# Hybrid decoder layer on 8 cores: order of the first loads, places of the gate matmuls and of three evictions, and the gate bias spread by TensorE instead of by DMA

## The chip, the cores and the metric

The program runs on all 8 cores of one Trainium2 chip, two dies of four cores each. The cores share nothing and never talk to each other: every core computes 64 of the 512 token rows of the output and redoes what those rows need of the others. The metric is the device time of the slowest core in microseconds (us), median of several executions.

Engines by the names of the profile: PE is TensorE's matmul, PEld its weight load, DVE VectorE, ACT ScalarE, POOL GpSimd, SP SyncE, which here does nothing but issue DMAs.

## The reference

For x of 512 tokens by 2048:

```python
h = rms_norm(x, norm_g)
q, k, v, g_attn, xr, g_lru, m_attn, m_lru = split(h @ w_in)      # 2048 x (6*1024 + 2*2048)
ya = moba_attention(rms_norm(q), rms_norm(k), v) * silu(g_attn)  # 8 heads of 128
xc = causal_depthwise_conv(xr, conv_w, conv_b)                   # 4 taps, 1024 channels
r, i = sigmoid(xc @ w_r + b_r), sigmoid(xc @ w_i + b_i)          # block diagonal, 8 blocks of 128
a = exp(-8 * r * softplus(-lambda));  h_t = a*h_{t-1} + sqrt(1-a*a)*(i*xc)
yb = h * silu(g_lru)
merged = sigmoid(m_attn) * (ya @ w_up_attn) + sigmoid(m_lru) * (yb @ w_up_lru)
x1 = x + merged @ w_out
pg = sigmoid(rms_norm(x1, ple_norm_g) @ w_ple_gate + b_ple_gate) # the gate bias is b_ple_gate, 2048 long
out = x1 + (p @ w_ple) * pg
```

All inputs and outputs are float32. Two key blocks of 256 and top 3 make the attention plain causal attention over the 512 tokens.

## The kernel before

**Slabs.** Every weight matrix is cut into slabs of 128 x 1024 float32 (512 KB). `SLABS` (lines 68 to 104) lists all 268 in the order in which TensorE uses them; w below is a slab's number. A *unit* slab is half the contraction of one head of xr or of k, over all 512 tokens: its float32 weights are split into a high and a low fp32r part (`split_hi` on ScalarE, L815, `split_lo` on VectorE, L982), and TensorE does 24 matmuls of 512 columns, three for each of 8 chunks of the contraction (L641 to L643). Three buffers hold split slabs. A *group* slab belongs to a projection of the core's own 64 tokens: two float32 matmuls (L651), which the profile records as four. Between the unit slabs lie group slabs: gl (LRU gate), q, ml, ga, ma and then ub. After the last unit come eight *rows* slabs with sixteen *v* slabs (attention's values), and then the tail: the rest of ub, ua, out, ple and gate, all group slabs.

**Loads.** SyncE walks `LOADS` (lines 123 to 141) in order and issues one DMA for each load, into one of 13 stage buffers and, later on, into memory that has come free. Before each issue it waits until the buffer's last content was used: `slab_used`, which counts slabs that TensorE has finished, for a group slab, or the split for a unit slab (`wait_freed`, L476). x arrives transposed in eight x slabs of two chunks each. They go before everything else, in this order (lines 125 and 126):

```python
first = ([("w", 0), ("x", 0), ("w", 1)] + [("x", i) for i in range(1, XT_SLABS // 2)] + [("w", 2), ("w", 3)]
         + [("x", i) for i in range(XT_SLABS // 2, XT_SLABS)])
```

Each x chunk is split as well: `x_hi` (ScalarE, L822) and `x_lo` (VectorE, L989). Slabs 0 and 1 (heads 0 and 1 of xr) need x slabs 0 to 3; slabs 2 and 3 need x slabs 4 to 7. ScalarE also squares each x slab (L827) and VectorE adds the squares up (L998).

**The steps.** What is no slab is a step. `make_steps` (L246) puts each step behind a slab, by a table of planned times: `DONE_US[w]` is the planned end of slab w, `when(us)` the first slab that ends at that time or up to 0.6 us before. Every engine walks the same list slab by slab and does its own part of each step, in that order, so a step that waits holds up all behind it on that engine.

**The LRU chain.** `CHAIN_US[u]` is the planned start of head u's chain: `xr_take` at 0 (eviction and four convolution taps, VectorE, L1047 and L1056), `xc_split` at +5 (ScalarE L907, then GpSimd L617, which make the high and the low part of the convolved xr), `gates` at +11 (six matmuls on TensorE, L759 to L761), `decay` at +12 (ScalarE L916 to L921: two sigmoids, exp, tanh; GpSimd L621), and after the next head's start `lru_root`, `lru_sqrt` (L928) and `scan` (L1068).

**The takes.** When a group's last slab is done, step `take` evicts its accumulator: at once, behind the slab e that ends the group (L285). For gl that is ScalarE L879 with VectorE L1085; for q ScalarE L889, then squares, a square root (L891) and three small VectorE operations (L1094 to L1101); for ml ScalarE L882.

**The gate bias** is wanted in the layout of the output, each half of the 128 partitions holding another 1024 of the 2048 numbers in each of its 64 rows. SyncE loads it so, behind the first v slab, by two DMAs that repeat 4 KB for 64 partitions each (L557), after the core's own x rows (L555) and a wait for the last attention scores (L554), since both lie where the keys were. It is used in the last evictions (L1122).

Of the kernel before, what the change touches and what calls it, by code (L numbers as in the profile page):

```python
# [16 lines left out]
P = 128  # L17
SEQ = 512
OWN = SEQ // CORES
# [7 lines left out]
PC = PLE // P  # L27
# [95 lines left out]
def make_loads():  # L123

    first = ([("w", 0), ("x", 0), ("w", 1)] + [("x", i) for i in range(1, XT_SLABS // 2)] + [("w", 2), ("w", 3)]
             + [("x", i) for i in range(XT_SLABS // 2, XT_SLABS)])
    loads = [(item,) for item in first + [("w", w) for w in range(4, PAIRS_FROM)]]
    loads += [(("w", w), ("w", w + 1)) for w in range(PAIRS_FROM, ROWS_AT[0], 2)]
    for i in range(0, XT_SLABS, 2):
        loads.append((("w", ROWS_AT[i]), ("w", ROWS_AT[i + 1])))  # L130
        for k in range(0, 4, 2):
            v = PAIR * (i - 1) + k
            if v >= 0:
                loads.append((("w", V_AT[v]), ("w", V_AT[v + 1])))
    last = NW - 2 - (NW - V_AT[KC - 2]) % 2
    loads += [(("w", w), ("w", w + 1)) for w in range(V_AT[KC - 2], last, 2)] + [(("w", w),) for w in range(last, NW)]
    return loads
# [108 lines left out]
def make_steps():  # L246
# [13 lines left out]
    for u, (kind, h) in enumerate(UNITS):  # L260
        e = UNIT_END[u]
        if kind == "xr":
# [4 lines left out]
            at_us(us + 11, "gates", u)  # L267
# [15 lines left out]
    for g, (kind, c) in enumerate(GROUPS):  # L283
        e = GROUP_END[g]
        at(e, "take", g)  # L285
# [6 lines left out]
        if kind == "out":  # L292
            at(later(e, 3), "x1_turn", c)
            if c == 1:
                at(later(e, 5), "x1_sum")
    at(YB_AT, "mask")
# [22 lines left out]
def layer(nc, w_slabs, w_pairs, x_rows, xT, x_own_in, pT_own, cols_in, bias_in, w_gates_in, valid_in, out):  # L319
    ctx = ExitStack()  # L320
    with ctx:
# [78 lines left out]
        mask = valid  # L400
        q_own = sb("q_own", [P, HEADS, OWN])
# [34 lines left out]
        def slot(item):  # L436
# [30 lines left out]
            sem(n) for n in ("merge_ready", "x1_squared", "x1_summed", "x1_rooted", "x1_inv"))  # L467
        z_sig, out_ready, stored = sem("z_sig"), sem("out_ready"), sem("stored")
# [44 lines left out]
        def _(sy):  # L513
            sy.dma_start(cols[:, :], cols_in).then_inc(cols_loaded, 16)
            for i, load in enumerate(LOADS):
# [37 lines left out]
                if (what, n) == ("w", V_AT[0]):  # L553
                    sy.wait_ge(scored, QUAD)  # L554
                    sy.dma_start(x1[:, :, :], x_own_in).then_inc(x1_loaded, 16)  # L555
                    for a in range(2):
                        sy.dma_start(gate_bias[a * OWN:(a + 1) * OWN, :, :], bias_in[a].partition_broadcast(OWN))\  # L557
                            .then_inc(bias_loaded, 16)
# [74 lines left out]
        def _(pe):  # L633
# [62 lines left out]
            for w in range(len(STEPS)):  # L696
# [40 lines left out]
                for name, n in STEPS[w]:  # L737
# [60 lines left out]
                    if name == "x1_turn":  # L798
                        wait_taken(pe, GROUP_OF["out", n])
                        turn(name, n, x1[:, n, :])  # L800
                    if name == "x1_sum":

                        pe.wait_ge(x1_squared, 2)
# [5 lines left out]
        def _(sc):  # L809
# [34 lines left out]
            x_hi(0)  # L844
            split_hi(1)
            for i in range(1, XT_SLABS // 2):
                x_hi(i)
            split_hi(2)
            x_square(0)
            x_square(1)  # L850
            x_hi(XT_SLABS // 2)
            split_hi(3)
            for i in range(XT_SLABS // 2 + 1, XT_SLABS):
                x_hi(i)
            for i in range(2, XT_SLABS):
                x_square(i)
            for w in range(len(STEPS)):
                for name, n in STEPS[w]:
# [103 lines left out]
                    if name == "px_keep":  # L962
# [5 lines left out]
                        if n >= 4:  # L968
                            sc.wait_ge(slab_used, V_AT[n - 4] + 1)
                        sc.activation(px[:, n % 4, :], main[n % 3][:, :], ACT.Identity,  # L970
                                      scale=cols[:, C_NORM + n:C_NORM + n + 1]).then_inc(px_ready, 1)
                    if name == "x1_sum":
# [5 lines left out]
        def _(dve):  # L978
# [35 lines left out]
            split_lo(1)  # L1014
# [4 lines left out]
            for i in range(2, XT_SLABS):  # L1019
                if i == XT_SLABS // 2:  # L1020
                    split_lo(2)
                    x_add(1)
                if i == XT_SLABS // 2 + 1:
                    split_lo(3)
                x_lo(i)
# [6 lines left out]
            for w in range(len(STEPS)):  # L1032
                for name, n in STEPS[w]:
# [47 lines left out]
                    if name == "take":  # L1081
# [36 lines left out]
                        if kind == "gate":  # L1118
                            dve.wait_ge(slab_used, GROUP_END[n] + 1)
                            dve.wait_ge(x1_inv, 1)  # L1120
                            dve.wait_ge(bias_loaded, 32)
# [28 lines left out]
                    if name == "exp":  # L1150
# [3 lines left out]
                                                 in1=rstd[:, :], op0=ALU.mult, op1=ALU.mult).then_inc(probs_ready, 1)  # L1154
                    if name == "probs_keep":
# [18 lines left out]
def build_program():  # L1174
    nc = bass.Bass("TRN2", target_bir_lowering=False)

    def dram(name, shape, kind="ExternalInput"):
# [5 lines left out]
          dram("pT_own", [P, PC, OWN]), dram("cols_in", [P, NCOLS]), dram("bias_in", [2, 1, 2, SEQ]),  # L1183
# [60 lines left out]
```

## Time and profile before

| | us |
|---|---|
| median of 3 runs | 504.19 (504.19 to 504.82) |
| the profiled execution | 503.94 |
| its span on the slowest core (core 6) | 502.4 |
| spans of the 8 cores | 499.7 to 502.4 |
| PE busy | 469.9 (94%) |
| DVE, ACT, POOL busy | 186.5, 183.1, 50.3 |
| DMA | 148.14 MB, mean 295 GB/s |

How to read it: the profiled execution's time is 1.54 us over its longest span. The span is counted from a core's first instruction to its last. The profile shows core 6 where nothing else is said. PEclk is the clock granted to TensorE as a share of 2.4 GHz; "DMA share" is the mean busy share of the 16 DMA engines. Times within rows are us from the span's start; "mean ns" and "idle" stand where a view has them.

### The profile page before, as it was taken

How to read it: one execution, taken by the hardware profiler on the slowest of the kernel's cores; microseconds unless marked ns; L12 is line 12 of the kernel's file. 1: busy time of each engine (PE TensorE's matmuls, PEld its weight loads, DVE VectorE, ACT ScalarE, POOL GpSimd, SP SyncE). 2: the span in 40 equal slices, each digit the busy share in tenths (PEclk: the TensorE clock that was granted, in tenths of full speed). 3: DMA queues.
4: the chain of work that ended last, by engine and by line, in shares of the span. 5: the costliest groups of instructions: out<-in, count | busy, mean ns of one | idle time of the engine just before them, and what ended most of it. 6: DMA issues, size and time to landing. Idle time of an engine off the chain costs nothing.

```text
span 502.4 us, 6504 instructions; the slowest of 8 cores (499.7 to 502.4 us)
## 1 busy us (share of the span) xinstructions
PE 469.9 (94%) x2205; PEld 271.1 (54%) x2205; DVE 186.5 (37%) x213; ACT 183.1 (36%) x232; POOL 50.3 (10%) x65
## 2 busy tenths in 40 slices
PE   1999999899989999999999999999999999999654
PEld 1786566465656556556656656437888733333111
DVE  3895663775396733422342015281110011010001
ACT  3963366838656671150250022352331100002100
POOL 1660131213122220000000000000000000000000
PEclk9989999999999999999999999999999999899999
DMA  7999998789769879989879999999999999999994
GB/s 196 337 284 342 309 294 263 218 254 271 224 176 302 292 221 314 339 254 299 287 209 298 277 292 344 347 310 350 346 334 346 336 346 336 335 350 339 349 333 145
DMA packets 33600, 148.14 MB, mean 295 GB/s; under 512 B 3872, under 2 KB 5024, under 8 KB 26144
## 3 DMA queue, kind: packets, MB, share of 16 engines
q1 hardware_dynamic: 32560, 146.80, 90.1%
q10 hardware_dynamic: 1008, 0.92, 0.6%
q8 instruction: 19, 0.31, 0.2%
q14 instruction: 13, 0.11, 0.1%
HBM read 147.18 MB, written 0.52 MB: 294 GB/s over the span
## 4 chain that ended last, share of the span: by engine, by line
PE 73%; SPq 9%; DMA 8%; ACT 4%; issue 3%; DVE 2%; POOL 1%; ACTq 0%; DVEq 0%; POOLq 0%
PE bank L651 24%; PE bank L641 11%; PE bank L642 10%; PE bank L643 10%; SPq L548 9%; DMA stages<-w_slabs 6%; PE bank L664 3%; PE bank L677 3%; PE bank L665 3%; PE bank L666 3%; DMA stages<-xT 2%; PE bank L692 1%; PE bank L759 1%; ACT L920 1%; ACT L916 1%
## 5 line engine op out<-in xcount | busy, mean ns | idle before, releaser
L641 PE MATMUL bank<-act,w_hl 128*128 128x512 f32 x256 | 105.6, 413 | 11.5 <-DVE act L989 11.5
L642 PE MATMUL bank<-act,w_hl 128*128 128x512 f32 x256 | 102.0, 398 | 0.0
L643 PE MATMUL bank<-act,w_hl 128*128 128x512 f32 x256 | 101.6, 397 | 0.0
L651 PE MATMUL bank<-stages,x_own 128*64 128x512 f32 x396 | 92.5, 600 | 0.0
L641 PEld LDWEIGHTS bank<-act,w_hl 128*128 128x128 f32 x256 | 49.2, 192 | 43.8 <-issue 34.3
L982 DVE TENSOR_TENSOR w_hl<-stages,w_hl 128x1024 fp32r<-128x1024 f32 x37 | 47.1, 1283 | 53.7 <-ACT w_hl L815 53.6
L643 PEld LDWEIGHTS bank<-act,w_hl 128*128 128x128 f32 x256 | 49.4, 193 | 10.8
L642 PEld LDWEIGHTS bank<-act,w_hl 128*128 128x128 f32 x256 | 49.4, 193 | 9.5 <-issue 0.2
L651 PEld LDWEIGHTS bank<-stages,x_own 128*64 128x64 f32 x396 | 25.6, 136 | 49.1 <-issue 49.1
L815 ACT CAST w_hl<-stages 128x1024 fp32r<-128x1024 f32 x37 | 38.1, 1038 | 29.1 <-DMA stages<-w_slabs 15.1
L1056 DVE SCALAR_TENSOR_TENSOR xc<-xr_pad,cols,xc 128x512 f32<-128x512 f32 x32 | 26.2, 820 | 3.9 <-DVE xr_pad L1047 1.4
L970 ACT ACTIVATE px<-bank,cols 128x512 f32<-128x512 f32 x16 | 11.0, 687 | 44.1 <-PE bank L666 44.1
L664 PE MATMUL bank<-probsT_hi,w_hl 128*128 128x512 f32 x64 | 25.7, 402 | 0.0
L665 PE MATMUL bank<-probsT_lo,w_hl 128*128 128x512 f32 x64 | 25.0, 390 | 0.0
L666 PE MATMUL bank<-probsT_hi,w_hl 128*128 128x512 f32 x64 | 24.9, 390 | 0.0
L916 ACT ACT_TABLE_LOAD x8 | 10.3, 1283 | 31.7 <-PE bank L761 24.1
L1139 DVE TENSOR_TENSOR k_area<-bank,rstd 128x512 f32<-128x512 f32 x8 | 5.5, 690 | 42.8 <-PE bank L643 42.8
L933 ACT ACTIVATE k_area<-k_area 128x512 f32<-128x512 f32 x8 | 5.0, 630 | 44.5 <-DVE k_area L1139 44.5
L1143 DVE RECIPROCAL s_own<-s_own 128x512 f32<-128x512 f32 x4 | 13.4, 3353 | 11.9 <-ACT s_own L940 11.9
L651 PE MATMUL bank<-stages,y_own 128*64 128x512 f32 x68 | 16.4, 617 | 0.8 <-ACT y_own L951 0.8
L621 POOL TENSOR_TENSOR scratch<-scratch,xc 128x512 f32<-128x512 f32 x8 | 10.3, 1288 | 66.7 <-ACT scratch L917 66.7
L617 POOL TENSOR_TENSOR parts<-xc,parts 128x512 fp32r<-128x512 f32 x8 | 12.4, 1548 | 34.2 <-ACT parts L907 34.2
(202 smaller groups left out, 501.5 us busy)
## 6 DMA issues: line engine op xcount, KB each, us to landing
stages<-w_slabs SPq DMA_DIRECT2D x132, 512.0 KB, 7.7
stages<-w_pairs SPq DMA_DIRECT2D x21, 1024.0 KB, 26.1
late_stages<-w_pairs SPq DMA_DIRECT2D x11, 1024.0 KB, 22.3
lru_stages<-w_pairs SPq DMA_DIRECT2D x7, 1024.0 KB, 23.2
ring_stages<-w_pairs SPq DMA_DIRECT2D x6, 1024.0 KB, 24.0
lru_stages<-w_slabs SPq DMA_DIRECT2D x10, 512.0 KB, 7.8
stages<-xT SPq DMA_DIRECT2D x8, 512.0 KB, 12.8
late_stages<-w_slabs SPq DMA_DIRECT2D x8, 512.0 KB, 10.4
```

Source lines behind the costliest of these rows:

```text
L548: sy.dma_start(slots_at(load[0], len(load)), src).then_inc(loaded[LOAD_SLOT[i]], 16)
L641: pe.matmul(dst, hi, act[:, k, 0, :], start=k == 0, stop=False)
L642: pe.matmul(dst, hi, act[:, k, 1, :], start=False, stop=False)
L643: mm = pe.matmul(dst, lo, act[:, k, 0, :], start=False, stop=k == KC - 1)
L651: mm = pe.matmul(dst[a * OWN:(a + 1) * OWN, :], own, slab[:, a * SEQ:(a + 1) * SEQ], start=k == 0, stop=last)
L664: pe.matmul(dst, w_hi[:, split, part], probsT_hi[:, t, :], start=t == 0, stop=False)
L665: pe.matmul(dst, w_hi[:, split, part], probsT_lo[:, t, :], start=False, stop=False)
L666: mm = pe.matmul(dst, w_lo[:, split, part], probsT_hi[:, t, :], start=False, stop=t == TT - 1)
L815: sc.copy(w_hi[:, at % SPLITS, :], slot(("w", w))).then_inc(w_hi_ready, 1)
L916: sc.activation(r_s, pk_r[:, :], ACT.Sigmoid, bias=b[0]).then_inc(r_ready, 1)
L982: dve.tensor_tensor(w_lo[:, at % SPLITS, :], slot(("w", w)), w_hi[:, at % SPLITS, :].bitcast(F32), ALU.subtract).then_inc(w_split, 1)
L1056: dve.scalar_tensor_tensor(out=xc, in0=xr_pad[:, k + 1:k + 1 + SEQ], scalar=tap, in1=xc, op0=ALU.mult, op1=ALU.add).then_inc(conv_done, 1)
```

## The change

1. The order of the first loads is w0, x0, x1, x2, x3, w1, x4, x5, w2, x6, x7, w3. The splits on ScalarE and VectorE are ordered to match.
2. `gates` of a head is put behind the first slab whose planned end is at least CHAIN + 8.5, where it was the first that ends at CHAIN + 10.4 or later. By the planned times it moves for seven of the eight heads: head 1 from behind slab 22 to behind 20, head 2 from 27 to 26, head 3 from 36 to 35, head 4 from 42 to 41, head 5 from 50 to 49, head 6 from 57 to 55, head 7 from 67 to 65. Slabs 22, 36 and 50 are unit slabs. `decay` and all else stays.
3. `take` of the groups gl, q and the first of ml moves to a later point between two steps of a chain: gl from behind slab 23 to behind 26 (after `lru_sqrt`, `scan` and the next split), q from 43 to 46 (right after `lru_sqrt`), ml from 63 to 65.
4. The bias is loaded as 4 rows of 2 KB, behind the load that holds the first ua slab and after a wait for the last softmax. VectorE makes a 4 x 256 selection matrix out of the identity (one copy), TensorE multiplies it with the four rows, two float32 matmuls of 512 columns with a contraction of 4, behind slabs 220 and 224 of the `out` projection, and ScalarE copies each result to `gate_bias`. The two spreading DMAs are gone.

```diff
-    first = ([("w", 0), ("x", 0), ("w", 1)] + [("x", i) for i in range(1, XT_SLABS // 2)] + [("w", 2), ("w", 3)]
-             + [("x", i) for i in range(XT_SLABS // 2, XT_SLABS)])
+    first = ([("w", 0)] + [("x", i) for i in range(4)] + [("w", 1), ("x", 4), ("x", 5), ("w", 2), ("x", 6), ("x", 7),
+                                                          ("w", 3)])
...
-            at_us(us + 11, "gates", u)
+            ready = us + 9.5
+            at_gates = min((w for w in range(NW) if DONE_US[w] >= ready - 1), key=lambda w: DONE_US[w])
+            at(at_gates, "gates", u, max(ready, us + 11))
...
-        at(e, "take", g)
+        calm = [us + (5.7 if kind == "q" else 9.5) for us in CHAIN_US]
+        if e < YB_AT and DONE_US[e] <= calm[-1]:
+            us = next(us for us in calm if us >= DONE_US[e])
+            at(when(us), "take", g, us)
+            assert when(us) < GROUP_START[g + 2]
+        else:
+            at(e, "take", g)
...
+    for c in range(2):
+        at(GROUP_START[GROUP_OF["out", 1]] + 4 + 4 * c, "bias", c)
...
-                    for a in range(2):
-                        sy.dma_start(gate_bias[a * OWN:(a + 1) * OWN, :, :], bias_in[a].partition_broadcast(OWN))\
-                            .then_inc(bias_loaded, 16)
+                if ("w", GROUP_START[TAIL]) in load:
+                    sy.wait_ge(probs_ready, QUAD)
+                    sy.dma_start(bias_rows, bias_in).then_inc(bias_loaded, 16)
...
+                    if name == "bias":                                            # TensorE
+                        pe.wait_ge(pick_ready, 1)
+                        pe.wait_ge(bias_loaded, 16)
+                        if n >= 1:
+                            pe.wait_ge(bias_kept, n)
+                        pe.matmul(kb_i[:, :], bias_pick[:, n * P:(n + 1) * P], bias_rows, start=True, stop=True)\
+                            .then_inc(bias_spread, 1)
...
             split_hi(0)                                                           # ScalarE
-            x_hi(0)
+            for i in range(XT_SLABS // 2):
+                x_hi(i)
             split_hi(1)
-            for i in range(1, XT_SLABS // 2):
-                x_hi(i)
-            split_hi(2)
             x_square(0)
             x_square(1)
-            x_hi(XT_SLABS // 2)
+            x_hi(4)
+            x_hi(5)
+            split_hi(2)
+            x_hi(6)
+            x_hi(7)
             split_hi(3)
...
+                    if name == "bias":                                            # ScalarE
+                        sc.wait_ge(bias_spread, n + 1)
+                        sc.copy(gate_bias[:, n, :], kb_i[:, :]).then_inc(bias_kept, 1)
...
             x_lo(0)                                                               # VectorE
-            split_lo(1)
             x_lo(1)
...
+            x_lo(2)
+            x_lo(3)
+            split_lo(1)
+            x_add(1)
+            x_lo(4)
+            x_lo(5)
+            split_lo(2)
+            x_lo(6)
+            x_lo(7)
+            split_lo(3)
...
-                            dve.wait_ge(bias_loaded, 32)
+                            dve.wait_ge(bias_kept, 2)
...
+                        if n == QUAD - 1:                                         # behind the last softmax
+                            dve.tensor_copy(bias_pick.rearrange("p (j n) -> p j n", j=4),
+                                            ident[0:4, 0:4].unsqueeze(2).broadcast_to([4, 4, OWN])).then_inc(pick_ready, 1)
```

## Rows read from the trace of the kernel before

**Rows 1.** The page, 40 slices of 12.6 us: granted clock in tenths, GB/s.
```profile
PEclk9989999999999999999999999999999999899999
GB/s 196 337 284 342 309 294 263 218 254 271 224 176 302 292 221 314 339 254 299 287 209 298 277 292 344 347 310 350 346 334 346 336 346 336 335 350 339 349 333 145
```

**Rows 2.** The view of the cores: span, mean granted clock.
```profile
core 1: 502.0 us, clock 0.966
...
core 5: 499.7 us, clock 0.986
core 6: 502.4 us, clock 0.984
```

**Rows 3.** Waits of TensorE, core 6: total us, times, longest us.
```profile
PE bank L641 <- DVE act L989: 11.5, 2, 10.6
PE bank L759 <- POOL parts L617: 3.9, 2, 2.0
```

**Rows 4.** Waits of the issuing queue, core 6: total us, times, longest us.
```profile
SPq L554 <- PE bank L784: 10.4, 1, 10.4
```

**Rows 5.** The chain that ended last, core 6: start us, us, what.
```profile
2.92 9.63 DMA stages<-xT
...
41.87 1.91 PE bank L748 x4
...
69.13 3.58 PE bank L651 x16
...
466.10 29.32 DMA stages<-w_slabs
```

**Rows 6.** Timeline of the start, core 6: start us, us, what, idle before it.
```profile
14.35 0.77 PE L641 MATMUL bank<-act,w_hl 128*128 128x512 f32 x1 [0.84 <-DVE act L989]
...
17.40 1.04 ACT L815 CAST w_hl<-stages 128x1024 fp32r<-128x1024 f32 x1 [0.28 <-DMA stages<-w_slabs]
...
18.54 1.23 DVE L982 TENSOR_TENSOR w_hl<-stages,w_hl 128x1024 fp32r<-128x1024 f32 x1 [0.48 <-ACT w_hl L815]
...
20.77 0.39 PE L641 MATMUL bank<-act,w_hl 128*128 128x512 f32 x1
```

**Rows 7.** Timeline around the LRU chain, core 6, ScalarE and GpSimd.
```profile
67.71 1.81 POOL L617 TENSOR_TENSOR parts<-xc,parts 128x512 fp32r<-128x512 f32 x1 [1.12 <-ACT parts L907]
...
79.92 1.28 ACT L916 ACT_TABLE_LOAD   x1 [9.38 <-PE bank L761]
...
87.01 1.28 ACT L879 ACT_TABLE_LOAD   x1
88.31 0.69 ACT L879 ACTIVATE tok<-bank,rstd_tok 128x512 f32<-128x512 f32 x1
...
133.07 1.28 ACT L891 ACT_TABLE_LOAD   x1 [1.74 <-DVE q_ss L1095]
```

**Rows 8.** Stretches of core 1: length, busy PE (count), PEld, DVE, ACT, POOL, clock, DMA share, GB/s.
```profile
90.00:93.30 3.30, 3.30 (x10) 0.91 (x10) 3.14 (x4) 1.67 (x3) 0.00 (x0) 0.50 0.00 0
```

**Rows 9.** Stretches of core 6, the same columns.
```profile
24.80:36.70 11.90, 11.90 (x47) 9.88 (x47) 11.21 (x13) 7.44 (x10) 8.48 (x11) 0.81 0.92 278
145.00:287.00 142.00, 142.00 (x612) 84.10 (x612) 58.40 (x63) 54.32 (x64) 10.77 (x10) 1.00 0.88 274
326.00:330.00 4.00, 4.00 (x22) 1.29 (x18) 3.65 (x3) 1.97 (x2) 0.00 (x0) 1.00 1.05 225
340.00:400.00 60.00, 60.00 (x451) 49.33 (x451) 6.13 (x5) 15.68 (x21) 0.00 (x0) 1.00 1.00 342
457.00:497.00 40.00, 29.14 (x126) 8.96 (x124) 2.41 (x5) 3.46 (x4) 0.00 (x0) 1.00 0.93 318
```

**Rows 10.** DMA issues, core 6: count, KB each, us from issue to landing.
```profile
gate_bias<-bias_in SPq DMA_DIRECT2D x2, 256.0 KB, 6.9
```

**Rows 11.** Waits of TensorE from 457 us to the end, core 1.
```profile
PE bank L651 <- DMA stages<-w_pairs: 2.5, 3, 1.4
PE bank L651 <- DMA px_stages<-w_pairs: 1.5, 1, 1.5
```

More of the change, by code:

```diff
@@ L400, in layer @@
         mask = valid
+        bias_pick = valid[0:4, 0:4 * OWN]
+        bias_rows = s_own[0:4, :]
         q_own = sb("q_own", [P, HEADS, OWN])
@@ L467, in layer @@
             sem(n) for n in ("merge_ready", "x1_squared", "x1_summed", "x1_rooted", "x1_inv"))
+        pick_ready, bias_spread, bias_kept = sem("pick_ready"), sem("bias_spread"), sem("bias_kept")
         z_sig, out_ready, stored = sem("z_sig"), sem("out_ready"), sem("stored")
@@ L800, in _ @@
                         turn(name, n, x1[:, n, :])
+                    if name == "bias":
[5 more added lines that the diff above has]
+                            .then_inc(bias_spread, 1)
                     if name == "x1_sum":
+                        pe.wait_ge(bias_kept, 2)
                         pe.wait_ge(x1_squared, 2)
@@ L843, in _ @@
             split_hi(0)
-            x_hi(0)
+            for i in range(XT_SLABS // 2):
+                x_hi(i)
             split_hi(1)
-            for i in range(1, XT_SLABS // 2):
-                x_hi(i)
-            split_hi(2)
             x_square(0)
             x_square(1)
-            x_hi(XT_SLABS // 2)
+            x_hi(4)
[3 more added lines that the diff above has]
+            x_hi(7)
             split_hi(3)
-            for i in range(XT_SLABS // 2 + 1, XT_SLABS):
-                x_hi(i)
             for i in range(2, XT_SLABS):
@@ L1018, in _ @@
             dve.tensor_tensor(qk_gain[:, :], cols[:, C_QG:C_QG + 1], cols[:, C_KG:C_KG + 1], ALU.mult).then_inc(gain_ready, 1)
[L1019 to L1025, printed above, removed]
+            x_lo(2)
[8 more added lines that the diff above has]
+            split_lo(3)
             dve.wait_ge(x_split, KC)
@@ L1182, in build_program @@
           dram("xT", [XT_SLABS, P, SLAB]), dram("x_own_in", [P, 2, SEQ]),
-          dram("pT_own", [P, PC, OWN]), dram("cols_in", [P, NCOLS]), dram("bias_in", [2, 1, 2, SEQ]),
+          dram("pT_own", [P, PC, OWN]), dram("cols_in", [P, NCOLS]), dram("bias_in", [4, SEQ]),
           dram("w_gates_in", [HEADS, P, 2 * P]),
@@ L1216 @@
                                    q_norm_g, k_norm_g)], axis=1))
-    bias_in = np.ascontiguousarray(f(b_ple_gate)[0].reshape(2, 2, SEQ).transpose(1, 0, 2).reshape(2, 1, 2, SEQ))
+    bias_in = f(b_ple_gate)[0].reshape(4, SEQ)
     w_gates_in = np.ascontiguousarray(np.concatenate([f(lru_wr)[0], f(lru_wi)[0]], axis=2))
```

## The prediction

> **What bounds the kernel now.** I read the slices of the page first. From the 25th slice on (301 us) the DMA rate is nearly flat, 310 to 350 GB/s until the last slice; before it the rate swings between 176 and 342 [rows 1]. So there are two regimes. Stretches of time confirm it: between 145 and 287 us TensorE is busy 142.00 of 142 us at full clock while the DMA share is 0.88; between 340 and 400 us the share is 1.00 at 342 GB/s [rows 9]. In the first regime TensorE sets the pace: SyncE may only issue when TensorE has freed a buffer, and a microsecond that TensorE loses delays every later load. In the second one the DMA engines always have work queued and TensorE has spare time. The chain of waits ends in this: its last transfer is issued at 466.10 and lands 29.32 us later, at 495.4 [rows 5], because it stands behind some 10 MB in the queue. TensorE is idle 10.9 of the last 40 us (40.00 less 29.14) [rows 9].
>
> So the end is: the moment at which the queue becomes full (set by TensorE's progress up to about 287 us), plus the bytes behind that moment at the rate of the DMA engines, plus 7 us of last evictions and store (502.4 less 495.4). Three things shorten it: lost time of TensorE before 287 us, bytes after it, and slow bytes after it. TensorE's waits tell what it loses in the first regime: 11.5 us for the low half of x, of which 10.6 is the first matmul's wait and 0.84 a second stop at 14.35 us, and 3.9 us in two stops of 2.0 us each in front of the gate matmuls, for GpSimd's L617 [rows 3, 6].
>
> The slowest core decides, and the cores differ: 502.4 on core 6, 502.0 on core 1, 499.7 on core 5 [rows 2]. I sum for cores 6 and 1.
>
> **The first loads.** x slab 1 is the fourth transfer and lands at 2.92 + 9.63 = 12.55 us [rows 5]; now it is the third. A slab of 0.524 MB takes 1.5 us at 342 GB/s [rows 9], so it lands at about 11.0, and the stop of 0.84 us at 14.35 goes: the split that ended 0.9 us before that matmul moves 1.5 us ahead. What is late next is slab 1, now sixth in the queue instead of third: 12.55 + 2 x 1.5 = 15.6 us. ScalarE is through with x slab 3 by then or soon after (15.9), and the cast takes 1.04 and the low half 1.23 us [rows 6], so it is ready at about 18.4. On core 6 TensorE started slab 1 at 20.77 [rows 6], having run its first 16 matmuls at 1.2 GHz, from 10.6 to 18.7 us with the stop in between. If the clock now rises without that stop at 14 to 15 us, as the cores that end early show it, slab 0 ends at about 17.7 and slab 1 starts at 18.4: a gain of 2.4 us, of which slab 2 takes back some (its split is then ready at about 24.2 against 23.9 for the end of slab 1). I take 2.2 for core 6. On the cores whose clock rose early already the same timeline has the old start of slab 1 at 18.3 to 19.2, so the same 18.4 leaves 0 to 0.8; I take 0.6 for core 1. Bounds: 0 (slab 1's later landing eats the gain) and 4.4: core 6 also ran at 0.81 of the clock for 11.90 us [rows 9], which costs 2.2, and it may or may not do so again.
>
> The stage buffers of x slabs 2 and 3 are now third and fourth in turn, and their squares come late; SyncE then issues slab 8 some 7 us later than now. At that time four further loads are queued, about 9 us of transfers, so this hides.
>
> **Gates and takes.** Both 2 us stops have a take in front of them. Head 2: ScalarE loads a table for 1.28 and takes gl for 0.69 [rows 7], 1.97 us, right ahead of the cast L907 which GpSimd's L617 and then the gates wait for. Head 5: the q take needs the square-root table, 1.28 us at 133.07 [rows 7], with waits for VectorE on either side, and VectorE's xr_take of head 5 comes after it. With the takes moved, both go: 3.9 us. On core 1 the first of these stops is followed by 3.30 us at half the clock [rows 8]; that costs another 1.65 us, and cores 0, 3 and 4 show the like. Core 6 does not.
>
> Could the earlier gates stop TensorE instead? For head 1 the low half is ready at 67.71 + 1.81 = 69.52 [rows 7]; slabs 18 to 21 run from 69.13 for 3.58 us [rows 5], 0.9 each, so slab 20 ends at 71.8 and 2.3 us are to spare. ScalarE idles 9.38 us before head 1's decay [rows 7]: gates that come 6.4 us earlier (slab 21 and unit slab 22, 0.9 + 5.5) let decay start 6.4 us earlier, so the xc_split of head 2 has moved away from its gates by more than those move. The same holds at heads 3 and 5, where the gates also jump a unit slab. Carrying head after head through in this way I find 2.5 to 5 us to spare for all of heads 2 to 7; the tightest are heads 1, 5 and 7. The q take now sits between lru_sqrt and scan of head 4 and delays that scan by some 4 us, and with it head 5's decay by 2; the xc_split of head 6 has to wait for its own rows until later than that. ScalarE saves a table load at the q take, as the square-root table is in place. I take 3.9 us on core 6 and 5.6 on core 1. Bounds: 0 (new stops as long as the old) and 5.6.
>
> **The gate bias.** The two DMAs carry 0.52 MB, 1.5 us at 342 GB/s. But they are slow besides: in 326 to 330 us, when they are in the queue (issue to landing 6.9 us [rows 10]), the engines are busy 1.05 and move 225 GB/s [rows 9], which is 0.90 MB in place of 1.37; the 0.47 MB missing are another 1.4 us. So 2.9 us of queue time go, with 1.5 and 3.2 as ends (the upper one by taking all shortfall of the neighbouring us too). They stand in the full queue, so each of these is a microsecond of the end as long as TensorE keeps up. Added: one DMA of 8 KB, two matmuls, two ScalarE copies of about 0.6 us and one small VectorE copy. The trace has no matmul with a contraction of 4; the nearest are L748, 1.91 us for two [rows 5], and the group slabs, 0.9 us for two half-wide ones. I take 1.0 each, 2.0 in all, on a TensorE that has 10.9 us to spare on core 6. On core 1 it has only 2.5 + 1.5 = 4.0 [rows 11]: loads 2.9 earlier and 2.0 more work ask for 4.9, so 0.9 is lost there and 2.0 remains. ScalarE and VectorE are nearly idle then (6.13 and 15.68 of 60 us [rows 9]). SyncE's new wait for the last softmax stands ahead of the ua slabs with about 25 us of transfers queued before it; the old wait of 10.4 us for the scores [rows 4] stays where it is, and x's own rows still follow it.
>
> **Sum.** Core 6: 502.4 - 2.2 - 3.9 - 2.9 = 493.4. Core 1: 502.0 - 0.6 - 5.6 - 2.0 = 493.8. Core 5 needs no more than 0.6 + 3.9 + 2.9 and ends at about 492.3. Slowest 493.8, plus the 1.54 us between span and time: 495.3. The profiled execution is 0.25 us under the median, so I predict 495.6.
>
> **Rivals.**
> (a) *The clock falls further.* TensorE's stops are what gives the load a rest. If 0.81 of the clock, seen for 11.90 us on core 6, spreads over the stretch before 287 us, each us in it costs 0.19. To lose the 8.6 us gained, 45 us of that stretch must run so; at 60 us the time is 495.6 + 11.3 = 506.9, slower than before. Against it: 142 us at 1.00 with TensorE busy throughout [rows 9], so an unbroken load alone does not bring it on, and the change removes only 4 us of rest in 280. For it: the fall at 24.8 us came on core 6 with no rest before it either.
> The Trainium skill, "TensorE: Matmul & The Clock Gate" (The HAM clock gate, Seeing it yourself), says of a peak-current limiter that it takes a die to 13/16 of the clock when three of its cores run dense matmuls, and to budget 1.95 GHz for them. By that rule the 142 us would have run at 0.81; the trace shows 1.00 and disagrees there, but shows 0.81 at 24.8 us.
> (b) *One stop stays, the bias is worth only its bytes.* A gate put ahead of a unit slab meets its GpSimd half late, 2.0 us, and the bias gives 1.5 in place of 2.9: 495.6 + 3.4 = 499.0. For it: seven gates move and I have carried the chain. Against it: the spare times above.
> (c) *The gain of TensorE does not reach the end.* If the queue has in truth been full earlier than 287 us, only the bias counts: 504.2 - 2.9 = 501.3. For it: the share is 0.88 on average, not 0.5. Against it: SyncE waits for buffers throughout, and the rate swings with TensorE's pace.
> (d) *More than forecast*: no fall of the clock on cores 6 and 7 at 24.8 us and no shortage of TensorE on core 1, 492.5 to 493.7.
> (e) *The parts cancel or don't bite*: within 0.2% of 504.2.
>
> **Chances.** Forecast (493.7 to 497.3) 0.52, (b) 0.20, (c) 0.08, (d) 0.08, (a) 0.08, (e) 0.04. A measurement of this kernel can tell 0.2%, 1 us, from no change. Faster is the forecast with (b), (c) and (d): 0.88; same 0.04; slower 0.08. The range takes the forecast, (b) and most of (d): 492.8 to 500.2.
>
> **What would show it.** In the profile after: slab 1 starts at about 18.4 us on every core; no row of L759 waiting for L617; no stretch at half the clock near 90 us; TensorE reaches the end of its unit slabs 6 us earlier; no dip of the rate to 225 GB/s behind the load of x's own rows; TensorE's waits for DMA in the last 40 us shrink on cores 0 to 3, to nearly nothing on core 1. I am wrong if TensorE stops at another gate, if the 0.81 clock appears between 90 and 287 us, or if the last landing moves by less than the unit slabs' end does.

## The result and the profile after

The changed kernel takes 500.25 us (median of 4 runs, 499.44 to 500.84), the kernel before beside it 504.5 (504.19 to 506.17). The ratio is 0.9904, with a 95% interval from 0.9885 to 0.9922: faster, by 4.3 us. Forecast were 495.6 us and a range up to 500.2: half of the gain that I summed is missing, and the median lies 0.05 us above the range's end, beside a kernel before that is 0.3 us slower here than the 504.19 that I forecast from. Times here are medians of all executions; ratios and intervals leave out those in which one die ran over 1% longer than the other at a lower clock or that took over 1.5% more than the fastest, so a time and its ratio can differ a little. The profiled execution took 500.6 us. Its cores, with span and mean granted clock, stand where [rows 2] stood:

```profile
core 0: 495.5 us, clock 0.998
core 1: 497.4 us, clock 0.995
core 2: 498.5 us, clock 0.991
core 3: 494.5 us, clock 0.999
core 4: 495.3 us, clock 0.994
core 5: 499.1 us, clock 0.996
core 6: 494.1 us, clock 0.997
core 7: 495.9 us, clock 0.998
```

Core 6, the slowest before, is now the first to end. It is within 0.7 us of what I summed for it (493.4), in part by luck, as said below. Core 5, the earliest before, is now the slowest and gained 0.6 us in all. The page of core 5, the granted clock and GB/s in 40 slices of 12.5 us, answers to [rows 1]; the waits of TensorE (us in total, times, longest) answer to [rows 3]:

```profile
PEclk9989999999999999999999999999999999999999
GB/s 210 311 227 305 340 319 241 221 323 253 226 249 302 274 220 315 359 242 302 271 223 302 280 319 337 329 336 344 339 326 341 332 343 341 349 345 341 348 314 130
...
PE bank L654 <- DVE act L1013: 10.9, 1, 10.9
PE bank L664 <- DMA stages<-w_pairs: 3.7, 3, 1.5
PE bank L654 <- DVE w_hl L1006: 3.6, 2, 3.1
```

Four of my signs are there: slab 1 starts at 17.7 to 19.4 us on all cores (forecast about 18.4), no wait for the gates' GpSimd half at all (3.9 us in two stops before), a granted clock under 0.9 in the third slice alone and in none near 90 us, and no dip behind x's own rows (below). The second stop for x's low half is gone too. Two signs are not there. The unit slabs should end 6 us earlier: they do by 6.9 us on core 6, but by 3.2 on core 1, and on core 5 they end 0.8 us later. TensorE's waits for DMAs in the last 40 us should shrink on cores 0 to 3, to nearly nothing on core 1: there they grew, from 4.0 to 10.1 us. And there is a new row, 3.6 us of waiting for `w_hl`, the low half of a weight slab, with one stop of 3.1 us. The third slice, 25 to 37 us, also has the rate of 227 GB/s where the slice before the change had 284.

Stretches of core 5 (length, busy us and count of PE, PEld, DVE, ACT, POOL, then clock, DMA share, GB/s) answer to [rows 9]:

```profile
34.30:37.60 3.30, 3.30 (x8) 0.51 0.59 176
145.00:287.00 142.00, 142.00 (x614) 84.39 (x612) 54.79 (x58) 49.54 (x60) 9.75 (x10) 1.00 0.84 279
323.60:327.60 4.00, 4.00 (x22) 1.31 (x20) 3.65 (x3) 1.97 (x2) 0.00 (x0) 1.00 1.01 351
457.00:497.00 40.00, 25.12 (x106) 7.23 (x102) 4.27 (x6) 2.54 (x3) 0.00 (x0) 1.00 0.82 280
```

The first row (PE alone was asked for) is new: 3.3 us at half the clock. The second is the regime of TensorE, unchanged. The third lies as far behind the issue of x's own rows as 326 to 330 us did before: 351 GB/s in place of 225, so the dip of the gate bias is gone. In the last one TensorE is idle 14.9 of 40 us, more than before: it is ahead of the loads, and the end is still a transfer.

Milestones read from each core's timeline tell where the time went. "Slab 121" ends near 285 us, shortly before the queue stays full; "x's rows" is the issue of x's own rows; behind the last landing both kernels have the same 7.0 us.

| core, kernel | start to end of slab 3 | to end of slab 121 | to issue of x's rows | to last landing | to the end | span |
|---|---|---|---|---|---|---|
| 6 before | 38.9 | 248.4 | 34.8 | 173.3 | 7.0 | 502.4 |
| 6 after | 36.4 | 244.1 | 34.8 | 171.9 | 7.0 | 494.1 |
| 1 before | 36.3 | 250.1 | 34.8 | 173.7 | 7.0 | 502.0 |
| 1 after | 39.2 | 244.1 | 34.8 | 172.4 | 7.0 | 497.4 |
| 5 before | 35.7 | 248.4 | 34.8 | 173.8 | 7.0 | 499.7 |
| 5 after | 41.5 | 243.4 | 34.8 | 172.4 | 7.0 | 499.1 |

The two stretches that gain, from slab 3 to slab 121 and from x's rows to the last landing, gain on every core. The first column gains 2.5 us on core 6 and loses 2.9 and 5.8 on cores 1 and 5.

The chain of core 5 (start us, us, what) shows how. It answers to [rows 5], and the two rows of ScalarE's timeline under it, with the idle time before them, show the same slab from ScalarE's side:

```profile
8.60 0.65 SPq L563
9.28 0.64 SPq L564
9.97 0.76 SPq L565
10.77 20.87 DMA stages<-w_slabs
31.77 1.05 ACT w_hl L836
...
32.92 1.24 DVE w_hl L1006
...
34.29 0.77 PE bank L654
...
462.60 29.46 DMA stages<-w_slabs
...
24.65 2.62 ACT L843 ACTIVATE act<-stages,cols 128x512 fp32r<-128x512 f32 x4 [0.80 <-DMA stages<-xT]
31.77 1.04 ACT L836 CAST w_hl<-stages 128x1024 fp32r<-128x1024 f32 x1 [4.50 <-DMA stages<-w_slabs]
```

L563 to L565 issue three small transfers: `valid` repeated over 128 partitions (256 KB), the first `w_gates` (128 KB) and `p_raw` (64 KB). The code hangs them on x slab 7. Before the change x slab 7 was the last of the first loads; now weight slab 3 comes behind it. x slab 7 lands at 25.84 us, and the three at 29.0, 30.0 and 30.2: the transfer list gives 20.4, 20.7 and 20.2 us from issue to landing:

```profile
valid<-valid_in SPq DMA_DIRECT2D x1, 256.0 KB, 20.4
w_gates<-w_gates_in SPq DMA_DIRECT2D x1, 128.0 KB, 20.7
p_raw<-pT_own SPq DMA_DIRECT2D x1, 64.0 KB, 20.2
```

Slab 3 lands 1.5 us behind them, at 31.64. So the three, 0.46 MB, held it up for 4.3 us on this core. Over the eight cores the same three landings take 1.6 us (core 6) to 5.7 us (core 2). ScalarE idles 4.50 us for it, its split takes 2.5 us more, and TensorE starts at 34.29 where it started at 30.11 before. On all eight cores TensorE stops ahead of slab 3, for 0.73 to 3.62 us; cores 2, 4 and 5 then also run 3.4 to 6.8 us at half the clock.

### The profile page after: what moved, and what is told of

It reads as the page before. It is cut to its first block, busy times and chain, and to the rows that moved or that the text cites. A ratio compares the mean times of both kernels' runs of the same rounds, so it can differ in the third digit from the quotient of the medians.

```text
span 499.1 us, 6521 instructions; the slowest of 8 cores (494.1 to 499.1 us)
## 1 busy us (share of the span) xinstructions
PE 466.5 (93%) x2209; PEld 270.2 (54%) x2209; DVE 186.2 (37%) x214; ACT 182.3 (37%) x232; POOL 46.8 (9%) x65
## 4 chain that ended last, share of the span: by engine, by line
PE 84%; DMA 10%; SPq 3%; DVE 1%; issue 0%; ACT 0%; DVEq 0%; ACTq 0%
PE bank L664 33%; PE bank L654 12%; PE bank L655 11%; PE bank L656 11%; DMA stages<-w_slabs 10%; PE bank L677 3%; PE bank L690 3%; PE bank L678 3%; PE bank L679 3%; SPq L561 3%; PE bank L705 1%; PE bank L772 1%; PE bank L774 1%; PE bank L773 1%; PE bank L793 1%; PE bank L797 1%
## 5 line engine op out<-in xcount | busy, mean ns | idle before, releaser
L654 PE MATMUL bank<-act,w_hl 128*128 128x512 f32 x256 | 105.3, 411 | 14.5 <-DVE act L1013 10.9
L1006 DVE TENSOR_TENSOR w_hl<-stages,w_hl 128x1024 fp32r<-128x1024 f32 x37 | 46.1, 1253 | 61.7 <-ACT w_hl L836 61.4
L656 PEld LDWEIGHTS bank<-act,w_hl 128*128 128x128 f32 x256 | 49.1, 192 | 10.9
L1082 DVE SCALAR_TENSOR_TENSOR xc<-xr_pad,cols,xc 128x512 f32<-128x512 f32 x32 | 27.3, 852 | 3.9 <-DVE xr_pad L1073 1.4
L679 PE MATMUL bank<-probsT_hi,w_hl 128*128 128x512 f32 x64 | 24.9, 390 | 0.0
L1169 DVE RECIPROCAL s_own<-s_own 128x512 f32<-128x512 f32 x4 | 13.4, 3353 | 11.9 <-ACT s_own L961 11.9
L630 POOL TENSOR_TENSOR parts<-xc,parts 128x512 fp32r<-128x512 f32 x8 | 13.5, 1684 | 24.4 <-ACT parts L928 24.4
L677 PEld LDWEIGHTS bank<-probsT_hi,w_hl 128*128 128x128 f32 x64 | 12.0, 187 | 4.2 <-issue 1.8
```

The lines of the kernel that those rows point to most:

```text
L654: pe.matmul(dst, hi, act[:, k, 0, :], start=k == 0, stop=False)
L656: mm = pe.matmul(dst, lo, act[:, k, 0, :], start=False, stop=k == KC - 1)
L677: pe.matmul(dst, w_hi[:, split, part], probsT_hi[:, t, :], start=t == 0, stop=False)
L679: mm = pe.matmul(dst, w_lo[:, split, part], probsT_hi[:, t, :], start=False, stop=t == TT - 1)
L1006: dve.tensor_tensor(w_lo[:, at % SPLITS, :], slot(("w", w)), w_hi[:, at % SPLITS, :].bitcast(F32), ALU.subtract).then_inc(w_split, 1)
L1082: dve.scalar_tensor_tensor(out=xc, in0=xr_pad[:, k + 1:k + 1 + SEQ], scalar=tap, in1=xc, op0=ALU.mult, op1=ALU.add).then_inc(conv_done, 1)
```

## Experiments

My theory after this comparison: the gates with the takes are worth what I forecast, the bias somewhat less, and the first loads lose instead of gaining because of the three small transfers. The rivals: (R1) the new order itself is bad, as weight slabs land too late for their splits; (R2) the parts don't add; (R3) the clock takes the gain. All ratios are to the kernel before on the same chip, with 95% intervals; that kernel took 509.4 us on the chip of the first four runs, 510.5 on that of the next four and 508.8 on that of the last four. What is said of the trace of before is of the first comparison throughout.

**One line moved.** The small transfers hang on weight slab 3.

```
-                if (what, n) == ("x", XT_SLABS - 1):
+                if (what, n) == ("w", 3):
```

> The changed kernel, with the three small transfers (validity row spread over 128 partitions, first gate weights, p) issued behind weight slab 3 instead of behind x slab 7, that is, ahead of slab 3. Theory A (the three small transfers stand between x slab 7 and slab 3 and hold slab 3 up): slab 3 lands at about 27.3 us instead of 31.6, TensorE's stop of 0.7 to 3.6 us in front of it and the half clock behind it go, the slab starts at about 29 to 30 us on every core, and the time is 495 to 497 us. Rival B (slab 3 is late because it is the twelfth load): the stop stays and the time is 500.

499.75 us, ratio 0.9801 (0.9767 to 0.9835), where the whole change had 0.9904. From the first matmul to the end of slab 3 (median of the cores, as in all that follows) it takes 24.6 us, against 27.7 in the changed kernel's trace and 25.3 in that of before. Core 5 has no stop ahead of slab 3, and between slab 3 and the last 30 us no core runs at half the clock.

**The first loads alone**: the kernel before with the new `first` and the new order of casts and low halves, and nothing else of the change.

> The kernel before with part 1 of the change alone (order of the first loads and splits). Theory A: slab 3 starts at 31 to 34 us on all cores, slabs 0 to 3 end 1 to 6 us later than before on the cores that started well, and the kernel is slower than before by 2 to 4 us: 506 to 508. Rival C (the order of the loads gives what was forecast, and the small gain of the whole comes from the gates or the bias giving less): 502 to 504.

511.03 us, ratio 1.0042 (1.0021 to 1.0062): this part alone is slower, by 2.1 us. First matmul to end of slab 3 is 28.6 us, 3.3 more than in the trace of before and 3.6 more than in the next run, which has the old order on the same chip (25.0).

**Gates and takes alone**: both edits of the plan, loads and bias as before.

> The kernel before with parts 2 and 3 alone (gates nearer their rows, takes between chain steps). Theory A and forecast: both stops of 2.0 us in front of the gate matmuls go, no half clock near 90 us, 3.9 us on the cores without it and 5.6 on those with it: 499 to 500.5. If 1 or 2 us come out, a new stop has to be seen on L759.

503.67 us, ratio 0.9894 (0.9862 to 0.9925). From slab 3 to slab 121 it takes 243.4 us (before 249.2), with no stop at a gate and no half clock.

**The gate bias alone.**

> The kernel before with part 4 alone (bias spread by TensorE). Forecast: 2.9 us of queue time less, 2.0 on cores of die 0: 501.5 to 502.2. From the two profiles (issue of the core's own x rows to the last landing: 173.9 before, 171.9 after) I now expect 1.9: 502.3. Bytes alone would give 1.5: 502.7.

507.04 us, ratio 0.9962 (0.9945 to 0.9979), 1.9 us. Between the landing of the load ahead of x's rows and that of the first load behind them lie 4.8 us in place of 7.8 (the two runs above with the old bias load have 7.5 and 7.6).

The three parts give +0.42, -1.06 and -0.38%, together -1.02; the whole change has -0.96. They add within their intervals (some 0.4% for the sum, 0.2% for the whole), and R2 is out as far as that reaches. R1 can't be the cause in the whole change, by the first run; the sixth tests the order by itself.

**The changed kernel again**, nothing edited, on another chip.

> The changed kernel as it is, on the chip and in the session of the other three, so that it can be set beside them and beside the version with the three small transfers behind slab 3 (0.980 of the kernel before). Theory A (they cost it a stop in front of slab 3): 0.990 of the kernel before, as in the first measurement. Rival B (chip and session made the difference): 0.980.

509.75 us beside 510.49, without a ratio. On this chip cores 6 and 7 run at 0.81 of the clock for long, with either kernel. Cores of this run, then stretches of its core 6, in the columns of above:

```profile
core 3: 497.7 us, clock 0.984
...
core 6: 507.8 us, clock 0.942
...
22.70:37.80 15.10, 13.39 (x50) 10.53 (x50) 10.33 (x12) 10.39 (x13) 4.50 (x10) 0.81 0.92 284
53.70:68.80 15.10, 15.10 (x58) 9.85 (x57) 7.47 (x10) 9.21 (x12) 3.51 (x3) 0.81 0.94 305
334.70:349.80 15.10, 15.10 (x59) 7.26 (x56) 7.05 (x11) 6.20 (x8) 0.00 (x0) 0.81 1.01 334
145.00:160.00 15.00, 15.00 (x67) 8.28 (x66) 11.18 (x12) 9.65 (x13) 4.03 (x3) 1.00 0.85 250
```

The three stretches at 0.81 are of some ten on this core, 151.5 us in all. The medians over all executions: cores 0 to 3 go from 501.7 to 496.7 us (gain 5.0, as on the first chip), cores 6 and 7 from 508.3 to 507.6 (0.7) at a mean clock that falls from .947 to .941. The slowest core decides, so in these six executions the change brings nearly nothing. Of core 6's 151.5 us at 0.81, 75.5 lie before 290 us, where TensorE sets the pace; in the traces of the next three runs, each with a part of the change, it is 45.4, 46.5 and 46.7. From slab 3 to slab 121 its four such stretches (60.4 us) make it 9.0 us slower than cores 0 to 3 (252.4 against 243.4), 0.15 us for each us.

**The order alone, with the line moved**: the second run's kernel with the edit of the first run.

> The kernel before with part 1 alone, but with the three small transfers issued behind weight slab 3. Theory A: no stop in front of slab 3, slabs 0 to 3 end 0.5 to 2 us earlier than before, no more: 0.996 to 0.999 of the kernel before, against 1.004 with the small transfers ahead of slab 3. Rival C (the new order of x itself costs): 1.000 or more.

509.57 us, ratio 0.9966 (0.9932 to 0.9999). First matmul to end of slab 3 takes 24.8 us. Against 1.0042 that is 0.8% for the place of three small transfers, in kernels that don't have the rest of the change (on two chips). The new order itself doesn't cost: its interval ends just under 1, and the medians of cores 0 to 3 over all executions go from 501.7 to 500.3 us. R1 falls; how much the order helps stays small and uncertain.

**The gates alone, the takes alone.** The first has the three lines with `ready` and `at_gates`, the second the lines with `calm`.

> The kernel before with part 2 alone (gates behind earlier slabs, takes where they were). Theory D (the takes are what held the gates up, and moving the gates alone makes it worse where a take is in front): the stop of head 2 goes, but the q take still delays head 5's xr_take, and the gates, now ahead of unit slab 50, wait 3 to 6 us there: 0.998 to 1.006 of before. Rival E (moving the gates is what removes the stops): 0.990 to 0.992, no wait on L759.

> The kernel before with part 3 alone (takes moved, gates where they were). Theory D: both stops go but for a rest of 0.1 to 0.3 us at head 2, as the table load and eviction of gl no longer stand ahead of L907 and the q take no longer ahead of head 5's xr_take: 0.989 to 0.992 of before, as much as parts 2 and 3 together gave (0.989). Rival E: at least one stop of 1 us or more stays, 0.994 or more.

Gates alone: 514.64 us, ratio 1.0057 (1.0024 to 1.009), slower. Takes alone: 507.84, ratio 0.9917 (0.988 to 0.9955). TensorE's first gate matmul of the head at which it stops longest, on core 2 of the first and then of the second kernel:

```profile
136.79 0.77 PE L761 MATMUL bank<-parts,wg_hi 128*128 128x512 f32 x1 [6.44 <-POOL parts L619]
...
86.88 0.48 PE L765 MATMUL bank<-parts,wg_hi 128*128 128x512 f32 x1 [0.53 <-POOL parts L623]
```

With the gates moved and the takes not, head 5's gates stand ahead of a unit slab (5.5 us), while its rows are still behind the q take: one stop of 6.44 us, and on all eight cores 6.8 us at half clock that begin 1.5 to 4.0 us before the stop ends. With the takes moved and the gates not, both stops of 2 us are gone but for 0.53 us. So the moved takes bring the gain, and they make room for the earlier gates, which lose by themselves. The stretch from slab 3 to slab 121 weighs the two: 249.2 us before, 251.9 with the gates alone, 244.7 with the takes alone, 243.4 with both. The earlier gates add 1.3 us to the 4.5 of the takes. On cores 0 to 3, which have no 0.81 before 320 us, the takes alone bring the median span from 501.7 to 496.3 us.

**The bias laid out in memory 128 rows long**: one transfer of the same 0.52 MB, read once and without repetition.

```
-                    for a in range(2):
-                        sy.dma_start(gate_bias[a * OWN:(a + 1) * OWN, :, :], bias_in[a].partition_broadcast(OWN))\
-                            .then_inc(bias_loaded, 16)
+                    sy.dma_start(gate_bias[:, :, :], bias_in).then_inc(bias_loaded, 16)
```

> The kernel before, with the gate bias loaded in the same place, but by one DMA from an input that already holds all 128 rows of 4 KB (0.52 MB, the same bytes, no DMA that repeats its source). Theory F (repeating 4 KB for 64 partitions is slow by itself, the 225 GB/s): the dip of the rate goes, 1.0 to 1.4 us come out: 0.997 to 0.998 of before, and x's own rows to the last landing takes 1.0 to 1.4 us less. Rival G (only the bytes count): 1.000, the dip stays.

509.14 us, ratio 1.000 (0.9981 to 1.0019). In the stretch from 3.9 to 7.9 us behind the issue of x's rows the rate is 303 to 389 GB/s on its cores, where the kernel before has 215 to 250 (row of core 3):

```profile
324.90:328.90 4.00, 4.00 (x22) 1.30 (x20) 3.65 (x3) 1.97 (x2) 0.00 (x0) 1.00 1.03 330
```

So the dip comes from the way in which the bias was loaded and not from its bytes. The edit changes two things at once, the repetition and the split into two transfers of 64 partitions each, and no run separates them. But the gap between the landings around x's rows only falls from 7.8 to 6.6 us (4.9 with no bias load), and of that 1 us the time shows nothing; its interval would let 1.0 us pass unseen. How the missing bytes of the dip are spread over the queue stays open.

**x's own rows early**, with the line of the first run: x1 gets memory of its own and is loaded behind slab 79 without a wait for the scores.

```
-                if (what, n) == ("w", V_AT[0]):
-                    sy.wait_ge(scored, QUAD)
+                if (what, n) == ("w", UNIT_END[HEADS + 1]):
```

> The changed kernel with the three small transfers behind slab 3, and the core's own x rows (0.52 MB) in memory of their own and loaded behind slab 79, in the stretch where the DMA engines have time to spare, without the wait for the last scores. If the end is set by the bytes in the full queue, 1.5 us less than the same version without it (the next run); if the queue's fullness is not what counts, no difference, 0.0 to 0.3 us.

498.90 us, ratio 0.9808 (0.9784 to 0.9833), the shortest time here; its ratio is no lower than the first run's 0.9801. The wait of 10.4 us for the scores [rows 4] is gone from the queue's waits, whose largest rows on core 5 are now (us in total, times, longest):

```profile
SPq L495 <- PE bank L664: 228.5, 126, 8.8
SPq L495 <- PE bank L690: 51.2, 12, 12.7
SPq L573 <- DVE gate_bias L1155: 31.6, 2, 22.1
SPq L555 <- ACT sq_slots L848: 10.5, 4, 8.0
```

**The moved line once more, and the changed kernel a third time**, as the two to compare on one chip.

> The changed kernel with the three small transfers behind slab 3, once more, beside the next one: theory A has it 2 to 4 us faster than the changed kernel on the same chip, where TensorE is not held at 0.81 of the clock for long; where it is, the slowest cores take back a part of it.

> The changed kernel on the chip of the other three: 0.990 of the kernel before (theory A), with a stop of 1 to 4 us in front of slab 3 on every core. On a chip that holds two cores at 0.81 for long, 0.995 to 1.000 of before, as the clock there falls in more stretches when TensorE has no stops.

499.64 us, ratio 0.9826 (0.9801 to 0.9851), and 503.42, ratio 0.9891 (0.9871 to 0.9911). The intervals don't touch: the place of the three small transfers alone is worth 0.65%, 3.3 us by the ratios and 3.8 by the medians. The span's median over all cores agrees: 496.3 against 499.5. First matmul to end of slab 3 is 24.9 and 28.3 us. The same two rows of ScalarE's timeline on core 5, with the line moved and then without:

```profile
25.42 1.05 ACT L836 CAST w_hl<-stages 128x1024 fp32r<-128x1024 f32 x1 [0.83 <-DMA stages<-w_slabs]
...
31.83 1.04 ACT L836 CAST w_hl<-stages 128x1024 fp32r<-128x1024 f32 x1 [4.84 <-DMA stages<-w_slabs]
```

The cast of slab 3 comes 6.4 us earlier. TensorE's wait for `w_hl` on this core is 3.2 us in two stops (2.9 the longer) without the move. Against the run with x's rows early, the moved line alone is 0.7 us slower by the medians of the times and 1.2 by those of the spans, which the intervals don't tell apart.

## Why the prediction was half right

**The first loads: the step that failed.** I forecast a gain of 2.2 us on core 6 and 0.6 on core 1, with 0 as the worst. What came was a gain of 2.5 on core 6, which has the shortest stop ahead of slab 3 (0.73 us), and losses of 2.9 on core 1 and 5.8 on core 5. The match on core 6 is luck: I had summed with its 11.90 us at 0.81 of the clock [rows 9], and they did not come again (the same stretch of core 6 after):

```profile
24.80:36.70 11.90, 11.17 (x49) 8.54 (x49) 8.72 (x9) 8.44 (x10) 2.31 (x7) 1.00 0.94 291
```

Its slabs 1 to 3 took 18.0 us before; at the full clock's 5.4 us a slab they would take 16.3. By this estimate 1.7 of the 2.5 us are the clock's and 0.8 the new order's. What I worked out for slab 1 held, and the stop at 14 us is gone. I ended the step with slab 2. I did not carry the list to its last entry, slab 3, nor ask which issues in the code hang on the entry that it was moved past; the three small transfers were in the code that the document shows. Carrying on by the same 1.5 us for each slab, with 4.3 for the three, would have put slab 3's split behind the end of slab 2. Of the loss on core 5, 3.1 us are the stop ahead of slab 3, 1.7 the half clock behind it (half of 3.4), and 0.8 a later start of slab 2. The pairs of runs with and without the moved line (0.9826 against 0.9891 on one chip) show that cause. With it moved, first matmul to end of slab 3 takes 24.6 to 24.9 us against 25.3 before, 0.4 to 0.7 less and near what I took for core 1; but kernels with the old order have 24.7 to 26.3 in their traces here, so what the order gives is not well measured.

**Gates and takes: the size right, the share of the gates not.** Forecast 3.9 us on core 6 and 5.6 on core 1; the milestones say 4.3 and 6.0, the median core 5.1, and the part alone 1.06% or 5.4 us. Half clock went with the stops: before, cores 0, 1, 3 and 4 had 3.4 us of it near 89 us; in the changed kernel no core has any between 39 and 460 us. I had put the gain down to the takes, and so it is: moved alone, they remove the stops but for 0.5 us. I had not seen that the moved gates by themselves make it slower (1.0057): the earlier gates have rows in time only because the q take moved too.

**The gate bias: right in kind, its size at the end not settled.** I took 2.9 us of queue time and, on core 6, the same at the end. The queue has it: the gap of 7.8 us became 5.0. At the end the part alone gives 0.38%, 1.9 us, with 1.1 to 2.8 by its interval. From x's rows to the last landing the median core goes from 174.0 to 171.9 us (2.1; 1.4 on core 6). Among the first four runs, on one chip, it is 177.1 and 177.4 us with the old bias load and 174.1 and 174.8 with the new one, 2.3 to 3.3. In kernels that agree in it this stretch lasts 171.9 to 175.7 us, so whether some 0.8 us of the 2.9 are lost on the way isn't shown.

For core 1 I cut the term to 2.0, because TensorE waited for DMAs only 4.0 us in its last 40 and would fall short. This step failed in kind: these waits are now 10.1 us. I had read the spare time off a TensorE that the clock held back. Core 1 before, then after:

```profile
473.00:488.00 15.00, 12.33 (x48) 3.43 (x44) 2.14 (x3) 1.91 (x2) 0.00 (x0) 0.81 0.99 332
473.00:488.00 15.00, 9.90 (x44) 3.21 (x44) 0.41 (x1) 0.00 (x0) 0.00 (x0) 1.00 0.98 327
```

The trace of before shows what that did. Cores 0 to 3 spend 76 us behind 328 us at 0.81, and TensorE idles 5.0 to 6.9 of their last 40 us; cores 4 to 7 spend 25 to 29 us so and idle 10.9 to 13.4. Yet the dies end alike, at 501.4 and 501.2 us in the median. Where the loads set the pace, 0.81 of the clock used up spare time of TensorE and, as far as the spans show, no time of the kernel.

**Does TensorE's gain reach the end?** Yes. From slab 121 to the issue of x's rows it is 34.8 us in every kernel here with that load in its place (36.6 to 37.0 on cores 6 and 7 of the gates alone and of the takes alone, which run at 0.81 of the clock for a part of it). And on one chip the gates and takes alone end slab 121 at 280.2 us and the order alone at 290.0 (median cores), while from x's rows to the last landing they take 177.1 and 177.4: what is won before stays. Rival (c) did not occur. Rival (b) named 499.0, near the time measured, but neither of its reasons is there: no gate stop remains, and in the queue the bias gives 2.8 us, more than the 1.5 of its bytes. Its time alone (1.1 to 2.8 us) can't tell the two.

**Rival (a), the clock.** On the chip of the result it did not occur: no 0.81 in the profile after. It is not the change that removed it either: the first four runs, on one chip, have none and the next four, on another, all have it for long, with parts of the change and with the whole. That chip shows what the rival would cost: the two cores with the lowest clock gained 0.7 us where the others gained 5.0, and a us at 0.81 cost 0.15 us before 290 us (I took 0.19) and nothing seen behind it. Whether the denser load or the chip's state at the time caused the fall from .947 to .941, and the 75.5 us at 0.81 before 290 us against 45 to 47, isn't settled. R3, the clock as the taker of the gain, so stays open for that chip; in the first comparison no more of it is there than the half clock around the stops ahead of slab 3. The Trainium skill, "TensorE: Matmul & The Clock Gate" (The HAM clock gate, Seeing it yourself), tells of a limiter that takes a die to 13/16 of the clock when three of its cores run dense matmuls. The row of 145 to 160 us above at 1.00, on a core that is at 0.81 in other stretches as dense, disagrees with dense matmuls as the sufficient cause, and of the same die cores 4 and 5 spend 75.5 us at 0.81 where cores 6 and 7 spend 151.5; the level itself agrees.

**The sum corrected.** With the small transfers behind slab 3 the whole change measured 0.9801 and 0.9826, 9 to 10 us, against 8.6 forecast. The agreement is rough: the gates and takes gave 5.1 us in the median core where I had 3.9 and 5.6, and the bias on core 1 was cut for a shortage that did not come. Core by core my error was 0.7 us on core 6, 3.6 on core 1 and 6.8 on core 5, which I had dismissed as the earliest. The term for the first loads was worst on the core that I had left ahead.

## What to carry to other kernels

A load that moves in an issue list also moves relative to everything that the code issues beside its neighbours: carry the list to its last entry, small transfers included, and compare each landing with its first use. Price small and repeated transfers by the time between landings, not by their bytes. Sum a change for the core that is earliest too, as a new stop that hits only some cores counts in full as soon as it hits one that becomes the slowest. Work that must come earlier needs its producers moved first; moved alone it stops the engine that it was to serve. Read an engine's spare time together with its clock in the same stretch: spare time at a lowered clock is not the spare time of the next execution.

## What the hardware showed beside

- Three transfers of 0.46 MB (256, 128 and 64 KB) took 4.3 us between the landing ahead of them and the last of their own, on core 5 of the changed kernel; 1.6 to 5.7 us over its eight cores, 4.0 in the median. On core 5 of the second run with the line moved they land 2.5, 1.0 and 0.9 us one behind the other. That is some 105 GB/s by their own bytes. The DMA engines together moved 246 GB/s in these 4.3 us, so bytes of loads behind them went through meanwhile; the full queue has 342.
- The bias load, two transfers that repeat 4 KB over 64 partitions each, lowers the rate of the whole queue for some 4 us (215 to 250 GB/s on the eight cores); one transfer of the same bytes over 128 partitions without repetition does not (303 to 389).
- TensorE's stop ahead of slab 3 went with half clock on cores 2, 4 and 5 (stops of 3.62, 2.25 and 3.13 us; 6.8, 3.4 and 3.4 us at half clock), not on core 1 (3.14 us) nor core 3 (2.05), nor where the stop was 1.7 or less. On core 2 slab 3 ended 11.8 us behind slab 2, where 5.4 are usual: the stop of 3.62 us cost 6.3. In the profile of the changed kernel's third measurement, stops of 2.35, 2.37 and 2.66 us brought 3.4 us at half clock and one of 3.95 brought 6.8, but one of 2.92 none.
- One level of the clock has two prices here: 0.15 us for each us at 0.81 where TensorE sets the pace, none seen where the loads do.
- The kernel before took 504.5, 508.8, 509.4 and 510.5 us in four sessions, the last three on three different chips. Only ratios within one session compare.
